# Attention of a hybrid encoder step: the sample's tile as the seventh query tile instead of the first

## The chip, the cores and the metric

The program runs on one core of a Trainium2 chip. The metric is the device time of one execution in microseconds (us), from start to end of the program. All data are fp32.

## What is computed

One inference step of two layers for two requests that share weights: a prompt of 2048 positions with no past, and a sample of 64 positions behind a cached past of 1024. Layer 0 runs latent attention and an mLSTM side by side, layer 1 a gated DeltaNet. Only the attention of layer 0 is touched here. Cut to what matters:

```
q = einsum('btc,chd->bthd', rmsnorm(q_a, g_q_a), w_q_b)         # 8 heads, 64 + 32 rotary columns
kv = einsum('bsc,chd->bshd', concat(c_past, c_new), w_kv_b)
k, v = kv[..., :64] with the rotary key beside it, kv[..., 64:]
s = einsum('bqhd,bkhd->bhqk', q, k) * 96 ** -0.5
mask = (kpos // 64)[None, :] <= (qpos // 64)[:, None]
o = einsum('bhqk,bkhd->bqhd', softmax(where(mask, s, -inf)), v)
```

A query tile of the prompt is 128 positions; tile t sees the keys of tiles 0 to t. The sample is one tile of 64 queries that sees 1024 + 64 = 1088 keys.

## The kernel before

The program is a chain of phases with a barrier between them: `setup`, `project_a` (the input projection of layer 0), `attend`, `mlstm`, `project_c`, `local`, `recur`. `project_a` leaves queries, keys and values of both requests in scratch tensors in HBM (`qT`, `kT`, `v`; the past's are `pkT` and `pv`). `attend` reads them back.

**Buffers of `attend`.** `kT` is one tensor of 96 partitions x 8 heads x 2112 key columns, `v` has 17 key tiles. Both are shared: the sample's 1088 keys use columns 1024 to 2111 and value tiles 8 to 16, which are the places of the prompt's key tiles 8 to 15 (key groups 2 and 3). A key group is 512 columns: `load_group(g)` (L866) loads 1.57 MB of keys and 1.05 MB of values. So groups 2 and 3 can only come when the sample's tile is done. Columns 0 to 1023 (groups 0 and 1) belong to the prompt alone. `load_s_keys(h)` (L862) brings one head of the sample's keys (0.39 MB of the past and 0.02 MB of new keys), and two DMAs bring the sample's values (2.10 and 0.13 MB). `load_q(k)` (L855) brings the queries of the k-th tile in the order, 0.39 MB, or 0.20 MB for the sample; two query buffers alternate, so from k = 2 on it waits until the scores of tile k - 2 are done.

**Order of the work.** `order` (L804) lists the tiles, and eight heads of each make the steps s = 0 to 135. One step on TensorE (PE), L974 to L991: `scores(s)` (L924) for this head; `turn` (L937), which transposes the probabilities of the head before, four key tiles to a group; `values` (L959), which multiplies the transposed probabilities of two heads with V, half of it in each of two steps; and 11 steps after a tile's first step `turn_back` (L971) for its output. VectorE (DVE) adds the mask (L1049, prompt tiles only), takes the row maximum (L1052, or L1055 and L1059 when the row has two pieces) and copies half of the transposed groups. ScalarE (ACT) takes the exponential (L1023) and copies the other half.

**Pieces.** The score buffer `ps` has room for two pieces of 1024 columns. A head with up to 8 key tiles has one piece, and the heads alternate between the two places, so the scores of head s + 1 can be made while head s is in its exponential. A head with 9 tiles or more (tiles 8 to 15, and the sample, whose 1088 keys are pieces of 1024 and 64) has two pieces that take both places: the scores of head s + 1 wait (L919) for the exponential of head s.

**Queues.** All loads of `attend` are issued by SyncE (SP) on one DMA queue, in program order; the gate rows (`gt`, 0.26 MB a tile) and the stores go out on GpSimd's (POOL) queue.

Of the kernel before, what the change touches and what calls it, by code (L numbers as in the profile page):

```python
# [31 lines left out]
NT = SEQ // P  # L32
NP = PAST // P
TS = NT
EPS = 1e-6
H, DN, DR, DV = 8, 64, 32, 64
# [18 lines left out]
def rows(t):  # L55
    return DEC if isinstance(t, int) and t == TS else P
# [706 lines left out]
def attend(nc, io, sc, K):  # L763


    with ExitStack() as ctx:
# [3 lines left out]
        def sem(name):  # L770
            return nc.alloc_semaphore("c_" + name)
# [28 lines left out]
        o_full, oT_out, o_back, o_out, den_own = (  # L800
            sem(n) for n in ("o_full", "oT_out", "o_back", "o_out", "den_own"))
        stored = [sem(f"stored{u}") for u in range(2)]

        order = [TS] + list(range(NT))  # L804
        N = H * len(order)
        keys = {t: (PAST + DEC if t == TS else (t + 1) * P) for t in order}
        tiles = {t: -(-keys[t] // P) for t in order}
# [5 lines left out]
        def at(t):  # L813
            return order.index(t)

        def head(s):
            return order[s // H], s % H
# [4 lines left out]
        for s in range(N):  # L822
            t, h = head(s)
# [29 lines left out]
        @block.sync  # L853
        def _(sp):
            def load_q(k):  # L855
                t = order[k]
                n = rows(t)
                if k >= 2:
                    sp.wait_ge(scored, piece_no[(k - 1) * H - 1, pieces[order[k - 2]] - 1])
                sp.dma_start(q[k % 2][:, :, :n], sc["qT"][:, :, t * P:t * P + n]).then_inc(q_in[k % 2], 16)  # L860

            def load_s_keys(h):  # L862
                sp.dma_start(kT[:, h, PAST:2 * PAST], sc["pkT"][:, h, :]).then_inc(s_keys_in[h], 16)
                sp.dma_start(kT[:, h, 2 * PAST:], sc["kT"][:, h, SEQ:SEQ + DEC]).then_inc(s_keys_in[h], 16)

            def load_group(g):  # L866
                sp.dma_start(kT[:, :, g * 512:(g + 1) * 512],
                             sc["kT"][:, :, g * 512:(g + 1) * 512]).then_inc(keys_in[g], 16)
                sp.dma_start(v[:, 4 * g:4 * g + 4, :], sc["v"][g * 512:(g + 1) * 512, :].rearrange(
                    "(t p) n -> p t n", p=P)).then_inc(vals_in[g], 16)  # L870

            load_q(0)
            load_s_keys(0)
            load_s_keys(1)
            sp.dma_start(v[:, NP:2 * NP, :], sc["pv"].rearrange("(t p) n -> p t n", p=P)).then_inc(s_vals_in, 16)
            sp.dma_start(v[:DEC, 2 * NP, :], sc["v"][SEQ:SEQ + DEC, :]).then_inc(s_vals_in, 16)
            for h in range(2, H):
                load_s_keys(h)
            load_q(1)
            load_group(0)  # L880
            load_group(1)
            for k in range(2, len(order)):
                load_q(k)
                if k == 2:
                    sp.wait_ge(o_full, 1)
                    load_group(2)
                    load_group(3)

# [1986 lines left out]
def build(nc, io):  # L2875
# [5 lines left out]
    with ExitStack() as ctx:  # L2881
# [29 lines left out]
        with ExitStack() as first:  # L2911
            keep(first, {"cs": [P, T1, DR], "g_kv": [P, KVL], "g_mout": [P, MH * MV], "b_if": [P, 8], "mif": [P, T1, 8]})
            K["b_i"], K["b_f"] = K["b_if"][:, 0:4], K["b_if"][:, 4:8]
            for n in ("g_kv", "g_mout"):
                K[n] = K[n][:, :]
            run(setup, project_a, attend, mlstm)
# [44 lines left out]
```

## Time and profile before

| | us |
|---|---|
| runs shown, median of 3 | 4053.11 |
| lowest and highest of them | 4046.92, 4058.23 |
| the profiled execution | 4049.58 |
| its span, first to last instruction | 4047.7 |
| first matmul of `attend`, us from the span's start | 1128.0 |
| first matmul of its second, third and fourth tile (prompt tiles 0, 1, 2) | 1182.6, 1199.9, 1218.4 |
| last scores of `attend` start | 1801.3 |

PE is busy in 94% of the span, DVE in 42%, ACT in 27%. A busy PE in these records is not a PE at its peak: matmuls are pipelined and their records overlap. The page also gives the TensorE clock that was granted, in tenths of full speed; full is 2.4 GHz, and the other level is 1.2 GHz. Over the whole span the mean is 0.951.

### The profile page before, as it was taken

Reading aid. Unit: us, or ns where it says so; the run is one execution under the profiler, and the core shown is the slowest. Engines: PE = TensorE matmul, PEld = TensorE weight load, DVE = VectorE, ACT = ScalarE, POOL = GpSimd, SP = SyncE. Lnnn points to the kernel's source line nnn. Section 1 sums busy time; section 2 is a strip of 40 time slices with the busy share of each in tenths; the row PEclk is TensorE's granted clock in tenths of the full one; section 3 lists DMA queues with packets and bytes.
Section 4 is the critical chain, followed back from the end, with each engine's and each line's share of the span. In section 5 each row is a group of like instructions: output and inputs, shape, how many; then the busy total and the mean of one; then the engine's idle time right before and its main releaser. Section 6 shows DMA issues by size and latency. Waiting matters only on the chain. (4 is left out here: it accounts for less than half of the span.)

```text
span 4047.7 us, 46479 instructions
## 1 busy us (share of the span) xinstructions
PE 3789.4 (94%) x17509; PEld 2187.4 (54%) x17509; DVE 1692.5 (42%) x2925; ACT 1089.3 (27%) x2792; POOL 402.0 (10%) x553
## 2 busy tenths in 40 slices
PE   6899999999979999998999499999999988799998
PEld 3455555555445555555555255545444448766665
DVE  2122222122135555544444154343344336577784
ACT  0211111111124444432121222223132235422222
POOL 0000000000000000000000010000000001344442
PEclk9899999999959999997999699999999998799999
DMA  5621221221071000004221511111111128955652
GB/s 179 230 63 59 73 70 55 64 76 51 27 185 49 25 22 19 10 11 152 96 92 57 214 41 52 48 52 60 44 55 37 50 68 232 260 140 156 179 145 80
DMA packets 346000, 362.15 MB, mean 89 GB/s; under 512 B 128227, under 2 KB 270094, under 8 KB 343630
## 3 DMA queue, kind: packets, MB, share of 16 engines
q1 hardware_dynamic: 311094, 322.28, 26.3%
q0 software_dynamic: 6880, 23.73, 1.9%
q10 hardware_dynamic: 27832, 13.52, 1.3%
q8 instruction: 125, 2.05, 0.2%
q14 instruction: 69, 0.57, 0.0%
HBM read 231.45 MB, written 128.01 MB: 89 GB/s over the span
## 5 line engine op out<-in xcount | busy, mean ns | idle before, releaser
L506 PE MATMUL a_bank<-a_w_in,a_hT 128*128 128x512 f32 (+5 forms) x2176 | 780.4, 515 | 2.2 <-ACT a_hT L596 2.2
L1813 PE MATMUL d_bank<-d_hT,d_w_in 128*128 128x512 f32 (+1 forms) x1920 | 725.8, 534 | 27.1 <-ACT d_hT L1861 22.5
L506 PEld LDWEIGHTS a_bank<-a_w_in,a_hT 128*128 128x128 f32 (+1 forms) x2176 | 383.8, 188 | 374.3 <-issue 325.1
L1813 PEld LDWEIGHTS d_bank<-d_hT,d_w_in 128*128 128x128 f32 x1920 | 338.1, 194 | 377.0 <-issue 372.1
L924 PE MATMUL c_ps<-c_kT,c_q 96*128 96x512 f32 (+5 forms) x688 | 306.0, 579 | 23.5 <-DMA c_kT<-scratch_kT 16.2
L1819 PE MATMUL d_bank<-d_w_in,d_hT 128*128 128x512 f32 (+3 forms) x816 | 272.3, 484 | 0.0
L2609 PE MATMUL r_bank<-k_w_next,r_mixT 128*128 128x512 f32 (+1 forms) x544 | 252.6, 615 | 2.1 <-ACT r_mixT L2667 2.1
L1931 DVE SCALAR_TENSOR_TENSOR d_cv<-d_xb,k_wconv,d_cv 128x512 f32<-128x512 f32 (+1 forms) x360 | 237.0, 658 | 12.8
L1327 PE MATMUL m_bank<-m_w_out,m_mixT 128*128 128x512 f32 (+1 forms) x544 | 237.3, 594 | 0.7 <-ACT m_mixT L1415 0.7
L1929 DVE TENSOR_SCALAR d_cv<-d_xb,k_wconv 128x512 f32<-128x512 f32 (+1 forms) x120 | 52.9, 441 | 402.7 <-ACT d_xb L1872 392.3
L1055 DVE TENSOR_REDUCE c_part<-c_ps 128x1 f32<-128x1024 f32 (+9 forms) x144 | 137.7, 960 | 190.4 <-PE c_ps L924 188.0
L924 PEld LDWEIGHTS c_ps<-c_kT,c_q 96*128 96x128 f32 (+1 forms) x688 | 125.2, 199 | 157.0 <-issue 133.4
L937 PE MATMUL c_pst<-k_consts,c_prob 128*128 128x128 f32 (+1 forms) x1160 | 199.9, 289 | 10.0 <-DVE c_probT L1000 6.0
L959 PE MATMUL c_pso<-c_probT,c_v 128*64 128x128 f32 (+1 forms) x2320 | 205.3, 293 | 0.2 <-DVE c_probT L1000 0.2
L1023 ACT ACTIVATE c_prob<-c_ps,c_negmax 128x1024 f32<-128x1024 f32 (+8 forms) x208 | 176.8, 851 | 91.9 <-DVE c_negmax L1059 48.6
L1819 PEld LDWEIGHTS d_bank<-d_w_in,d_hT 128*128 128x128 f32 (+1 forms) x816 | 133.9, 193 | 122.5 <-issue 122.0
L1007 ACT ACTIVATE c_probT<-c_pst 128x512 f32<-128x512 f32 (+3 forms) x172 | 94.0, 547 | 322.9 <-PE c_pst L937 322.7
L937 PEld LDWEIGHTS c_pst<-k_consts,c_prob 128*128 128x128 f32 (+1 forms) x1160 | 134.7, 147 | 83.2 <-issue 51.5
L1327 PEld LDWEIGHTS m_bank<-m_w_out,m_mixT 128*128 128x128 f32 (+1 forms) x544 | 100.7, 188 | 125.0 <-issue 125.0
L2609 PEld LDWEIGHTS r_bank<-k_w_next,r_mixT 128*128 128x128 f32 (+1 forms) x544 | 99.9, 190 | 118.3 <-issue 113.9
L1875 ACT ACTIVATE d_xb<-d_cv 128x512 f32<-128x512 f32 (+1 forms) x120 | 66.6, 555 | 356.1 <-DVE d_cv L1931 356.1
L1872 ACT ACTIVATE d_xb<-d_bank 128x512 f32<-128x512 f32 (+1 forms) x120 | 62.6, 522 | 356.5 <-PE d_bank L1813 349.2
(364 smaller groups left out, 4415.0 us busy)
## 6 DMA issues: line engine op xcount, KB each, us to landing
k_n_kv<-scratch_qkv SPq DMA_DIRECT2D x17, 1024.0 KB, 5.1
scratch_qkv<-d_ts SPq DMA_DIRECT2D x64, 256.0 KB, 2.3
a_w_ada<-in_c_w_ada SPq DMA_DIRECT2D x16, 768.0 KB
d_w_in<-in_c_w_in SPq DMA_DIRECT2D x6, 2048.0 KB, 13.2
l_kT<-scratch_g_kT SPq DMA_DIRECT2D x17, 512.0 KB, 5.3
l_qT<-scratch_g_qT SPq DMA_DIRECT2D x17, 512.0 KB, 5.9
k_n_kT<-scratch_g_kT SPq DMA_DIRECT2D x17, 512.0 KB, 5.7
r_qT<-scratch_g_qT SPq DMA_DIRECT2D x17, 512.0 KB, 8.3
```

Source lines behind the costliest of these rows:

```text
L506: mm = nc.tensor.matmul(o[:n, 0:w], hT[u][:, k, :n], w_in[:, k, c0:c0 + w], start=(k == 0), stop=(k == KD - 1))
L924: mm = nc.tensor.matmul(ps[:n, o:o + b - a], q[k % 2][:, h, :n], kT[:, h, col0[t] + a:col0[t] + b], start=True, stop=True)
L937: mm = nc.tensor.transpose(pst[c % 2][:w, j % 4, :n], prob[s % 2][:n, j * P:j * P + w], ident[:n, :n])
L959: mm = nc.tensor.matmul(pso[k % 2][u * DV:(u + 1) * DV, h0 // 2, :n], v[:w, col0[t] // P + j, (h0 + u) * DV:(h0 + u + 1) * DV], probT[(2 * ...
L1007: return nc.scalar.activation(out, src, ACT.Copy)
L1023: nc.scalar.activation(prob[s % 2][:n, c0:c1], ps[:n, o:o + c1 - c0], ACT.Exp, bias=negmax[:n, s % 2:s % 2 + 1], accum_out=sums[at(t) % 2] ...
L1055: nc.vector.tensor_reduce(part[:n, s % 2, i:i + 1], ps[:n, o:o + c1 - c0], AXX, ALU.max).then_inc(part_max, 1)
L1327: mm = nc.tensor.matmul(o[:n, :], mixT[:, k, :n], w_out[:, k, half * 512:(half + 1) * 512], start=(k == 0), stop=(k == KD - 1))
L1813: mm = nc.tensor.matmul(o[:, 0:w.w], w_in[:, k, w.a * P:(w.a + 1) * P], hT[w.r % 2][:, k, 0:w.w], start=(k == 0), stop=(k == KD - 1))
L1819: mm = nc.tensor.matmul(o[:n, 0:width], hT[w.r % 2][:, k, w.a * P:w.a * P + n], w_in[:, k, c0:c0 + width], start=(k == 0), stop=(k == KD - 1))
L1931: ins = nc.vector.scalar_tensor_tensor(cv[:, 0:w.w], xb[u][:, j:j + w.w], tap[j], cv[:, 0:w.w], ALU.mult, ALU.add)
L2609: mm = nc.tensor.matmul(o[:n, :], mixT[:, k, :n], w_out[:, k, half * 512:(half + 1) * 512], start=(k == 0), stop=(k == KD - 1))
```

## The change

The tile order becomes 0, 1, 2, 3, 4, 5, sample, 6, 7, ..., 15. The loads at the start follow that order: queries of tile 0, key group 0, queries of tile 1, key group 1, and then the sample's eight heads of keys and its values. Groups 2 and 3 are loaded when the output of the sample's tile is complete (`o_full` of the seventh tile instead of the first), behind the queries of the ninth tile in the order. No computation is added or taken away.

```diff
-        order = [TS] + list(range(NT))
+
+        order = list(range(6)) + [TS] + list(range(6, NT))
...
             load_q(0)
-            load_s_keys(0)
-            load_s_keys(1)
+            load_group(0)
+            load_q(1)
+            load_group(1)
+            for h in range(H):
+                load_s_keys(h)
             sp.dma_start(v[:, NP:2 * NP, :], sc["pv"].rearrange("(t p) n -> p t n", p=P)).then_inc(s_vals_in, 16)
             sp.dma_start(v[:DEC, 2 * NP, :], sc["v"][SEQ:SEQ + DEC, :]).then_inc(s_vals_in, 16)
-            for h in range(2, H):
-                load_s_keys(h)
-            load_q(1)
-            load_group(0)
-            load_group(1)
             for k in range(2, len(order)):
                 load_q(k)
-                if k == 2:
-                    sp.wait_ge(o_full, 1)
+                if k == at(TS) + 2:
+                    sp.wait_ge(o_full, at(TS) + 1)
                     load_group(2)
                     load_group(3)
```

On SP's queue at the start of `attend` (`c_q` are queries, `c_kT` keys, `c_v` values; `scratch_pkT` and `scratch_pv` are the past's) there stood before:

```order
L860 DMA c_q<-scratch_qT 96x8x64
L863 DMA c_kT<-scratch_pkT 96x1024
L864 DMA c_kT<-scratch_kT 96x64
L863 DMA c_kT<-scratch_pkT 96x1024
L864 DMA c_kT<-scratch_kT 96x64
L875 DMA c_v<-scratch_pv 128x8x512
L876 DMA c_v<-scratch_v 64x512
```

and now stands:

```order
L861 DMA c_q<-scratch_qT 96x8x128
L868 DMA c_kT<-scratch_kT 96x8x512
L870 DMA c_v<-scratch_v 128x4x512
L861 DMA c_q<-scratch_qT 96x8x128
L868 DMA c_kT<-scratch_kT 96x8x512
L870 DMA c_v<-scratch_v 128x4x512
L864 DMA c_kT<-scratch_pkT 96x1024
```

The queries of the third tile, which were issued behind groups 0 and 1, and long after them (its buffer's tile had to be scored first), are now issued behind the sample's loads. This is the end of the first batch on SP's queue now:

```order
L864 DMA c_kT<-scratch_pkT 96x1024
L865 DMA c_kT<-scratch_kT 96x64
L879 DMA c_v<-scratch_pv 128x8x512
L880 DMA c_v<-scratch_v 64x512
L861 DMA c_q<-scratch_qT 96x8x128 x4
L861 DMA c_q<-scratch_qT 96x8x64
L861 DMA c_q<-scratch_qT 96x8x128 x2
```

The first of the four behind L880 is the third tile's; what moved ahead of it is 5.6 MB of the sample's keys and values.

On PE, the first heads of `attend` before (scores L924, transposes L937):

```order
L924 MATMUL c_ps<-c_kT,c_q 64x512 x2
L924 MATMUL c_ps<-c_kT,c_q 64x64
L924 MATMUL c_ps<-c_kT,c_q 64x512 x2
L924 MATMUL c_ps<-c_kT,c_q 64x64
L937 MATMUL c_pst<-k_consts,c_prob 128x64 x8
```

and now, where the sample's tile comes between tile 5 and tile 6 (scores L923, transposes L936, values L958):

```order
L923 MATMUL c_ps<-c_kT,c_q 128x512
L923 MATMUL c_ps<-c_kT,c_q 128x256
L936 MATMUL c_pst<-k_consts,c_prob 128x128 x4
L958 MATMUL c_pso<-c_probT,c_v 64x128 x2
L936 MATMUL c_pst<-k_consts,c_prob 128x128 x2
L958 MATMUL c_pso<-c_probT,c_v 64x128 x4
L923 MATMUL c_ps<-c_kT,c_q 64x512 x2
L923 MATMUL c_ps<-c_kT,c_q 64x64
L936 MATMUL c_pst<-k_consts,c_prob 128x128 x4
L958 MATMUL c_pso<-c_probT,c_v 64x128 x2
```

The sample's first scores now stand behind tile 5's last, and among tile 5's remaining transposes and values.

## Rows read from the trace of the kernel before

**Rows 1.** The page: span, and the granted clock in 40 slices.
```profile
span 4047.7 us, 46479 instructions
PEclk9899999999959999997999699999999998799999
```

**Rows 2.** Busy time by stretch of `attend`: sample, tiles 0, 1, 2 (columns first).
```profile
core 0: us, PE busy (x) PEld busy (x) DVE busy (x) ACT busy (x) POOL busy (x), PEclk, DMA share, GB/s
...
1128.00:1183.00 55.00, 49.15 (x205) 23.95 (x205) 15.20 (x34) 14.95 (x43) 0.00 (x0) 0.50 0.79 193
1183.00:1200.00 17.00, 15.15 (x101) 10.48 (x100) 7.53 (x25) 5.03 (x21) 1.11 (x2) 0.50 0.47 102
1200.00:1218.00 18.00, 16.66 (x59) 9.60 (x59) 8.39 (x23) 6.02 (x21) 1.09 (x2) 0.50 1.03 267
1218.00:1228.50 10.50, 10.38 (x34) 5.33 (x31) 3.51 (x9) 2.97 (x10) 0.00 (x0) 0.50 0.17 43
1228.60:1240.00 11.40, 9.33 (x62) 5.17 (x61) 6.42 (x15) 5.24 (x14) 1.08 (x2) 1.00 0.22 54
```

**Rows 3.** Timeline, start of `attend` (start us, us, engine, what, idle before).
```profile
1119.11 0.68 SPq L860 DMA_DIRECT2D c_q<-scratch_qT  x1
...
1128.02 3.89 PE L924 MATMUL c_ps<-c_kT,c_q 96*64 96x512 f32 x6 [16.22 <-DMA c_kT<-scratch_kT]
...
1131.73 1.35 DVE L1055 TENSOR_REDUCE c_part<-c_ps 64x1 f32<-64x1024 f32 x2 [17.34 <-PE c_ps L924]
...
1133.29 1.11 ACT L1023 ACTIVATE c_prob<-c_ps,c_negmax 64x1024 f32<-64x1024 f32 x1 [20.96 <-DVE c_negmax L1059]
...
1134.63 3.86 PE L924 MATMUL c_ps<-c_kT,c_q 96*64 96x512 f32 x6 [2.73 <-ACT c_prob L1023]
...
1182.55 0.80 PE L924 MATMUL c_ps<-c_kT,c_q 96*128 96x128 f32 x2
```

**Rows 4.** Timeline of PE, tiles 0 to 2; and what one line's instructions waited for.
```profile
1193.92 0.64 PE L924 MATMUL c_ps<-c_kT,c_q 96*128 96x128 f32 x2
...
1199.90 1.22 PE L924 MATMUL c_ps<-c_kT,c_q 96*128 96x256 f32 x2
...
1218.35 1.65 PE L924 MATMUL c_ps<-c_kT,c_q 96*128 96x384 f32 x2
...
  DMA c_q<-scratch_qT: 0.5, 1
```

**Rows 5.** SP's issues, DMA issues (KB, us to landing), and one stretch as in rows 2.
```profile
1146.29 5.36 SPq L869 DMA_DIRECT2D c_v<-scratch_v  x1
...
c_v<-scratch_v SPq DMA_DIRECT2D x1, 1024.0 KB, 22.2
...
1190.90 0.56 SPq L867 DMA_DIRECT2D c_kT<-scratch_kT  x1
...
c_kT<-scratch_kT SPq DMA_DIRECT2D x1, 1536.0 KB, 10.2
...
c_q<-scratch_qT SPq DMA_DIRECT2D x1, 384.0 KB, 4.0
...
1160.00:1170.00 10.00, 9.82 (x51) 5.08 (x51) 2.25 (x6) 3.81 (x11) 0.00 (x0) 0.50 0.77 196
```

**Rows 6.** Timeline, prompt tile 8: nine key tiles, two pieces, full clock.
```profile
1373.72 2.21 PE L924 MATMUL c_ps<-c_kT,c_q 96*128 96x512 f32 x6
...
1375.74 1.23 DVE L1055 TENSOR_REDUCE c_part<-c_ps 128x1 f32<-128x1024 f32 x1 [1.81 <-PE c_ps L924]
...
1378.98 2.21 PE L924 MATMUL c_ps<-c_kT,c_q 96*128 96x512 f32 x6 [0.85 <-ACT c_prob L1023]
...
1396.45 1.88 PE L924 MATMUL c_ps<-c_kT,c_q 96*128 96x512 f32 x4
```

**Rows 7.** As rows 2: a stretch of tile 3, and two of `local`.
```profile
1245.60:1249.10 3.50, 2.17 (x18) 1.23 (x17) 1.33 (x3) 2.30 (x6) 0.00 (x0) 1.00 0.00 0
3348.30:3351.60 3.30, 2.32 (x21) 2.16 (x21) 2.47 (x5) 1.03 (x2) 0.63 (x1) 1.00 0.67 225
3351.70:3355.00 3.30, 3.30 (x18) 3.30 (x17) 0.00 (x0) 1.45 (x6) 0.00 (x0) 0.50 0.81 164
```

## The prediction, made before the changed kernel ran

> **What bounds the kernel now.** I read the page first: the span and the slices of the granted clock [rows 1]. One slice of `attend` stands at 5 where its neighbours stand at 9. The busy times by stretch then show what that slice is [rows 2]: through the sample's tile, tiles 0 and 1 and the first 10 us of tile 2 the clock is 0.50 (1.2 GHz), and from 1228.6 it is 1.00 (2.4 GHz). PE had stood idle for 16.2 us before its first matmul, waiting for keys [rows 3]. It then had 55 us of the sample's work without getting the full clock back, and got it in tile 2. The timeline of the start [rows 3] shows what a head of the sample is made of. Scores start at 1128.02, DVE's maximum at 1131.73, the exponential at 1133.29, the next head's scores at 1134.63. The next scores need the exponential, since both places of the score buffer are taken. So this is a loop of 6.6 us, of which the 3.71 us to DVE's start are PE at half clock; the whole tile takes 1182.55 - 1128.02 = 54.5 us, 6.8 a head. The landings [rows 5] show the second resource: SP's queue carries the first batch, 11.4 MB, from 1119.1 until the last piece lands at 1146.29 + 22.2 = 1168.5, which is 0.231 MB/us. The stretch before 1170 still shows a DMA share of 0.77.
>
> The change moves 54.5 us of half-clock work to a place where the clock is full, and puts 5.6 MB of loads ahead of the third tile's queries. I count up to the first scores of tile 2, which come after the sample's tile before and ahead of it now, and then add the sample's tile where it now stands.
>
> **Start.** Now the first matmul needs the queries of tile 0 and all of key group 0. A key group that was issued into an empty queue landed 10.2 us after its issue at 1190.90 [rows 5]. Here it stands behind 0.39 MB of queries, 1.7 us at 0.231, with 0.5 MB of gate rows on POOL's queue beside it, at most 2.2 us. Issued at about 1119.7 it lands between 1131.6 and 1133.8; I take 1132.5, against 1128.0 before: 4.5 us later. The clock has fallen in both.
>
> **Tiles 0 and 1 at half clock.** Tile 0 took 17.35 us before (1182.55 to 1199.90), but its first steps carried the sample's transposes and values. Its last four steps took 1199.90 - 1193.92 = 6.0 us [rows 4], so eight take 12, and 12.5 with the empty pipeline at the start. Tile 1 took 18.4 us, 0.5 of it a wait for queries [rows 4]; I take 18. PE would be ready for tile 2 at 1132.5 + 12.5 + 18 = 1163. The values of group 0 (1.05 MB, 4.5 us after its keys, so 1137) are first needed at step 3, about 1138, and group 1 only by tile 4: both are covered.
>
> **The third tile's queries.** Their DMA is the next in SP's queue behind everything else. Its wait, for tile 0's scores, is met by 1145, and SP was done with issuing the first batch at 1151.7 before [rows 5], 17 us ahead of the drain. So it is not late in issuing, but it is last in the queue. The batch is 11.6 MB now (tile 0's queries are 0.20 MB more than the sample's), with these queries 12.0 MB. At 0.231 MB/us that is 52 us from 1119.1, and the larger gate row adds 0.6: 1171.7, and I take 1172. In an idle queue such a load takes 4.0 us [rows 5]. PE waits 9 us for it, and the 4.5 us of the late start vanish in that wait: tile 2 starts at 1172 however fast tiles 0 and 1 are. Before, it started at 1218.35. To here the changed kernel is 46.3 us ahead. The rate is the unknown: at 0.267 MB/us, the rate of the stretch 1200 to 1218 [rows 2], the queries land at 1164; at 0.196, the rate of the last stretch, which is idle at its end [rows 5], at 1180.
>
> The Trainium skill (DMA: Bandwidth & Descriptors, Specifications) gives a core about 358 GB/s of HBM. By that the 12.0 MB would take 33.5 us and be there by 1153, the 9 us wait would be nothing, and the sum below would be that of the first rival. The trace disagrees: the first batch came at 231 GB/s, with a DMA share of 0.77 in its last, partly idle stretch.
>
> **The sample's tile at full clock.** Tile 8 has the same two pieces at full clock [rows 6]: DVE starts 2.02 us after the scores, and scores follow scores after 5.26 us. The sample has no mask, and 64 columns in its second piece. From DVE's start to the next scores it took 1134.63 - 1131.73 = 2.90 us, on engines whose clock does not fall. So a head takes 2.02 + 2.90 = 4.92 us. PE's own work, 6.8 us at half clock at most, is below that at full clock, and what is left of tile 5's transposes and values fits into the slack. Eight heads are 39.4 us. The turn-back of the tile before falls into these steps; in tile 8 the four steps up to 1396.45 took 22.7 us, 1.7 more than four loops of 5.26, and some of that is queueing. I take 1.6: 41.0 us in all, bounds 39.4 and 44 (eight steps of tile 8's kind with its turn-back). What the sample leaves over for tile 6's steps (9 transposes and values of 64 columns a head) is no more than what tile 5 left there before (6 of 128).
>
> **Groups 2 and 3** now wait for the sample's output, three steps into tile 6. Tile 8 comes 13 steps of over 4 us later, 50 us, and the two groups are 5.2 MB, 23 us at 0.231. Queued behind SP's wait are the queries of tile 8, with the same 50 us. I cost this at nothing; without that cover tile 8 would wait. The end of `attend`, and all that follows, keeps its order.
>
> **Sum.** -46.3 + 41.0 = -5.3 us against the profiled 4049.58, so 4044.3. That execution stands 3.5 us below the median of 4053.11; carried over, the forecast is 4047.8 us. I assume that the clock rises about 10 us into tile 2, as before, since the work from there on is the same; 3 us earlier or later moves the sum by 1 us. Its own range is 4041 to 4055.
>
> **Rivals.**
> *The queries are not late.* Either the queue drains faster or PE reaches tile 2 later by itself. Then the tile starts at PE's 1163, and the sum is 1163 - 1218.35 + 41 = -14.3: 4038.8. For it: 267 GB/s in one stretch. Against it: the very same 11.4 MB took until 1168.5.
> *The clock falls in the sample's tile, and the change makes the kernel slower.* The place is the sample's eight heads, now between tiles 5 and 6. PE has work there for some 3.4 us (half of 6.8) out of 4.9. What the rows say of such stretches is mixed [rows 7]: in tile 3, at full clock, a stretch with PE busy for 2.17 us of 3.50 kept the full clock, in `local` one with 2.32 of 3.30 was followed by half clock. And once it is low, the sample's work does not bring it back: it did not in 55 us [rows 2]. Then the tile costs 54.5 + 1.6 = 56 us and tile 6 starts at half clock, about 3 us more until it rises: -46.3 + 59 = +12.7, 4065.8. It decides against the change if the fall comes in the first three heads (each head at half clock costs 1.9 us, and 5.3 are there to lose). Against it: no stretch of tiles 3 to 8 fell.
> *The clock rises late.* The wait of 9 us before tile 2 is an idle PE, and the full clock could come only in tile 4. Tiles 2 and 3 then stay at half clock for some 35 us, at which a quarter to a third more time is needed than at full clock: +10, so +5 and 4058. Against it: tile 2's own heads, which raised it before, have no idle time in them.
> *That it does not do what it says*, that is, the first matmul waits for far more than group 0: no, SP's order puts nothing else ahead.
>
> **How the numbers follow.** Forecast 0.68, queries in time 0.12, clock falls 0.12, clock rises late 0.08. About 0.3% of the time, 12 us, is what a measurement of this kernel can tell from no change. Faster by more: the first rival and a little of the forecast's own tail, 0.14. Slower by more: the clock that falls, and a little of the late rise, 0.13. Within: 0.73. The range takes in the first rival's 4038.8 and goes up to the late rise and halfway into the fall: 4037 to 4064.
>
> **What would show it.** In the changed profile: the first scores at about 1132; 128-column scores at half clock; a wait of PE for queries before tile 2's scores, ending near 1172; the full clock from about 1182; the sample's scores 4.9 us apart, clock 1.00; no wait for keys at tile 8. The forecast is wrong if tile 2 starts more than 5 us from 1172, if the sample's heads are 6.8 us apart, or if the clock has another fall in `attend`.

## The result and the profile after

The changed kernel takes 4059.72 us, the median of 12 runs (4050.12 to 4069.17), against 4050.48 us for the kernel before in 12 runs beside it (4042.78 to 4058.23). The ratio is 1.0026, with a 95% interval of 1.0017 to 1.0035: it is slower by 7 to 14 us. The forecast was 5.3 us faster, and no measurable change. The median lies inside the stated 4037 to 4064 us, since that range reached halfway into the rival with the fallen clock, and outside the 4041 to 4055 of the sum itself. What came is the second rival: the clock fell in the sample's tile.

The page of the changed kernel, the slices of the granted clock, beside [rows 1]:

```profile
PEclk9999999999968999997999599999999998799999
```

The dip in `attend` is shallower at its start (6 for 5) but goes on into the next slice (8). Stretches of the changed kernel: tiles 0 and 1 with the wait for queries, tile 2 up to the rise and behind it, the sample up to the fall (two stretches), its rest, tile 6 up to the rise and behind it. Columns as in [rows 2].

```profile
core 0: us, PE busy (x) PEld busy (x) DVE busy (x) ACT busy (x) POOL busy (x), PEclk, DMA share, GB/s
1132.30:1173.00 40.70, 25.99 (x95) 15.57 (x95) 13.51 (x42) 10.66 (x41) 1.08 (x2) 0.50 1.05 253
1173.00:1189.00 16.00, 15.42 (x53) 8.48 (x54) 5.54 (x14) 4.37 (x12) 0.00 (x0) 0.50 0.00 1
1189.10:1194.70 5.60, 5.07 (x35) 2.84 (x34) 4.32 (x10) 2.43 (x8) 1.07 (x2) 1.00 0.39 90
1264.80:1281.20 16.40, 14.00 (x88) 6.77 (x83) 5.72 (x14) 6.60 (x18) 0.00 (x0) 1.00 0.10 24
1281.30:1284.60 3.30, 1.98 (x30) 1.50 (x29) 1.75 (x4) 2.20 (x7) 0.00 (x0) 1.00 0.00 0
1284.70:1314.00 29.30, 28.72 (x137) 14.94 (x137) 9.41 (x21) 7.80 (x23) 1.11 (x2) 0.50 0.12 31
1314.00:1325.50 11.50, 11.50 (x49) 6.38 (x48) 3.32 (x6) 2.24 (x5) 0.00 (x0) 0.50 0.02 3
1325.70:1349.00 23.30, 22.47 (x164) 13.76 (x162) 12.91 (x22) 9.98 (x19) 1.12 (x2) 1.00 0.79 194
```

The timeline of the same kernel shows the start, the wait for the third tile's queries, and the place of the fall (start us, us, engine, what, idle before):

```profile
1132.30 1.22 PE L923 MATMUL c_ps<-c_kT,c_q 96*128 96x128 f32 x4 [22.51 <-DMA c_kT<-scratch_kT]
...
1172.97 1.65 PE L923 MATMUL c_ps<-c_kT,c_q 96*128 96x384 f32 x2 [11.15 <-DMA c_q<-scratch_qT]
...
1279.29 2.02 PE L923 MATMUL c_ps<-c_kT,c_q 96*64 96x512 f32 x6 [0.38 <-ACT c_prob L1022]
...
1284.92 1.11 PE L970 MATMUL c_pso<-k_consts,c_oT 128*128 128x128 f32 x4 [1.64 <-ACT c_oT L1031]
1285.97 3.89 PE L923 MATMUL c_ps<-c_kT,c_q 96*64 96x512 f32 x6
```

The scores of one head of the sample take 2.02 us at 1279.29 and 3.89 us at 1285.97, which is their length in [rows 3]. Between the two PE waited 1.64 us for ScalarE's copy of tile 5's output, and then the turn-back already ran at half clock (1.11 us for four transposes). From there to 1325.6 the clock is 0.50.

The two profiled executions, piece by piece in us (first scores to first scores of the next tile, read from the timelines; the difference is after minus before):

| | before | after | difference |
|---|---|---|---|
| end of `project_a` on PE | 1111.8 | 1109.8 | -2.0 |
| from there to the first scores of `attend` | 16.2 | 22.5 | +6.3 |
| first scores to those of tile 2 (before: the sample's tile and tiles 0 and 1; after: tiles 0 and 1 and the wait for queries) | 90.3 | 40.7 | -49.7 |
| tile 2 | 20.6 | 21.8 | +1.2 |
| tiles 3, 4, 5 | 70.1 | 70.0 | -0.1 |
| sample, between tiles 5 and 6 | - | 49.2 | +49.2 |
| tile 6 | 30.7 | 35.7 | +5.0 |
| tiles 7 to 15 to the end of `attend` | | | 0.0 |
| end of `attend` on PE | 1816.6 | 1826.5 | +9.9 |

The phases behind it take 2.4 us more in this pair (spans 4047.7 and 4060.0). In the traces of the other kernels below that remainder lies anywhere between -5.3 and +1.9 us against the kernel before and does not follow the edits, so I read nothing from it.

### The profile page after: what moved, and what is told of

Its sections match the earlier page's. It is cut to its first block and busy times, and to the rows that moved or that the text cites. A ratio compares the mean times of both kernels' runs of the same rounds, so it can differ in the third digit from the quotient of the medians.

```text
span 4060.0 us, 46479 instructions
## 1 busy us (share of the span) xinstructions
PE 3792.9 (93%) x17509; PEld 2193.4 (54%) x17509; DVE 1691.8 (42%) x2925; ACT 1090.0 (27%) x2792; POOL 404.2 (10%) x553
## 5 line engine op out<-in xcount | busy, mean ns | idle before, releaser
L923 PE MATMUL c_ps<-c_kT,c_q 96*128 96x512 f32 (+5 forms) x688 | 302.1, 573 | 38.1 <-DMA c_kT<-scratch_kT 22.5
L1930 DVE SCALAR_TENSOR_TENSOR d_cv<-d_xb,k_wconv,d_cv 128x512 f32<-128x512 f32 (+1 forms) x360 | 236.9, 658 | 12.8
L923 PEld LDWEIGHTS c_ps<-c_kT,c_q 96*128 96x128 f32 (+1 forms) x688 | 124.8, 199 | 167.7 <-issue 127.0
L936 PE MATMUL c_pst<-k_consts,c_prob 128*128 128x128 f32 (+1 forms) x1160 | 200.1, 289 | 10.1 <-DVE c_probT L999 5.6
L958 PE MATMUL c_pso<-c_probT,c_v 128*64 128x128 f32 (+2 forms) x2320 | 205.5, 292 | 0.2 <-DVE c_probT L999 0.2
L1006 ACT ACTIVATE c_probT<-c_pst 128x512 f32<-128x512 f32 (+4 forms) x172 | 94.1, 547 | 322.9 <-PE c_pst L936 322.6
L936 PEld LDWEIGHTS c_pst<-k_consts,c_prob 128*128 128x128 f32 (+1 forms) x1160 | 134.5, 146 | 85.3 <-issue 53.6
```

The costliest lines, as they stand in the source:

```text
L923: mm = nc.tensor.matmul(ps[:n, o:o + b - a], q[k % 2][:, h, :n], kT[:, h, col0[t] + a:col0[t] + b], start=True, stop=True)
L936: mm = nc.tensor.transpose(pst[c % 2][:w, j % 4, :n], prob[s % 2][:n, j * P:j * P + w], ident[:n, :n])
L958: mm = nc.tensor.matmul(pso[k % 2][u * DV:(u + 1) * DV, h0 // 2, :n], v[:w, col0[t] // P + j, (h0 + u) * DV:(h0 + u + 1) * DV], probT[(2 * ...
L1006: return nc.scalar.activation(out, src, ACT.Copy)
L1930: ins = nc.vector.scalar_tensor_tensor(cv[:, 0:w.w], xb[u][:, j:j + w.w], tap[j], cv[:, 0:w.w], ALU.mult, ALU.add)
```

## Experiments

Unless said otherwise an edit is made to the changed kernel. All are compared with the kernel before; the changed kernel stands at 1.0026 [1.0017, 1.0035]. Gains in us are differences of medians, those against the changed kernel between different series (the kernel before had medians from 4048.06 to 4050.48 us in them); by the ratios the gains are 1 to 2.5 us smaller. Each kernel has one trace, and what it shows of the clock is one execution.

### 1. The third tile's queries ahead of the sample's loads

```diff
             load_group(1)
+            load_q(2)
             for h in range(H):
                 load_s_keys(h)
```

> The changed kernel with one load moved: the queries of the third tile (prompt tile 2) go onto SP's queue behind key group 1 and ahead of the sample's 5.6 MB. Theory: in the changed kernel PE stood idle 11.2 us before tile 2 for these queries alone, and this idle time is on the path. Then tile 2 starts about 1162 instead of 1173, the sample's loads land around 1172, long before tile 5 ends, and the time falls by about 11 us to 4049 (ratio to the kernel before 0.9995). Rival: the time up to tile 2 is given back, because the clock rises at the same time of the run as before (1189) and not with tile 2's work; then tiles 2 and 3 get more half-clock steps and no more than 5 us are won, 4055 to 4060.

Measured: 4046.09 us, ratio 0.9996 [0.9988, 1.0005], 13.6 us below the changed kernel. In its timeline SP waits for tile 0's scores before it goes on, and tile 2 has no wait left: its first scores come at 1164.5, 18.2 us after tile 1's.

```profile
1130.88 4.38 SPq L870 DMA_DIRECT2D c_v<-scratch_v  x1
1144.71 0.58 SPq L861 DMA_DIRECT2D c_q<-scratch_qT  x1
```

The first theory holds: the 11 us were on the path. Counted from the end of `project_a`, tile 2 starts 10.8 us earlier than in the changed kernel's trace, and `attend` ends 13.3 us earlier. The clock rose at 1184.8, 20.3 us into tile 2 and not 16 us as in the changed kernel or 10 as before, which gave 1.6 us back. The other 4.1 us are a later fall: it comes at 1283.8, with the sixth head instead of in the fourth, so that the sample takes 45.8 us instead of 49.2 and tile 6 35.0 instead of 35.7. The full clock came back at 1300.9 in the sample's last head, and was gone again from 1304.3 to 1314.5. Whether the moved load has a part in the later fall is not shown; experiment 3 shows that the place differs between executions of the same work.

### 2. Does more work on PE keep the clock? Doubled transposes

```diff
-                for j in range(4 * g, min(4 * g + 4, tiles[t])):
+                for _ in range(2 if t == TS else 1):
+                    for j in range(4 * g, min(4 * g + 4, tiles[t])):
```

> The changed kernel, with each transpose of the sample's probabilities made twice into the same place (the result is the same; 72 more transposes of 64 columns, 0.5 us a head at full clock). Theory: the clock fell in the sample's fourth head because PE had too little to do beside the exponential's loop of 4.85 us; with more work it stays at full clock, all eight heads stay at 4.8 to 4.9 us apart except the one with the turn-back (6.7), the tile takes 41 us instead of 49.2 and tile 6 30.7 instead of 35.7: 13 us less, 4047 (ratio 0.999). Rival: what PE does in the tile has no part in the fall (it comes from the position, or by chance); then the clock falls as before and the extra work at half clock costs 0.5 to 1 us a head: 4060 to 4066.

Measured: 4060.88 us, ratio 1.0027 [1.0016, 1.0039]. The clock fell at 1283.3, in the fourth head again, and the tile took 52.2 us. The rival's number came out, and doubled transposes are no cure.

### 3. Tripled transposes in one head only

```diff
-                for j in range(4 * g, min(4 * g + 4, tiles[t])):
+                for _ in range(3 if t == TS and h == 2 else 1):
+                    for j in range(4 * g, min(4 * g + 4, tiles[t])):
```

> The changed kernel, with the transposes of the sample's third head alone made three times (same result); they run in the step that ends in the turn-back of tile 5, where PE stood idle 1.64 us just before the clock fell. If this one step makes the fall: no fall, as in the kernel with all heads' transposes doubled, 13 us less than the changed kernel, 4047. If the whole tile has too little work: the clock falls in another head, later, and less than 13 us are won, in the mean of the runs 4050 to 4058. If the work has no part in it: 4060.

Measured: 4055.43 us (4043.05 to 4061.83 in 12 runs), ratio 1.0012 [1.0002, 1.0022]. In the profiled execution the clock fell at 1277.5, in the third head, before the step with the added transposes and the turn-back had begun (its scores start at 1283.8). Up to the fall this execution ran the changed kernel's work, and lost the clock one head earlier; the tile and tile 6 together took 89.4 us, 4.5 more than there. The median is 4 us lower all the same, in the range that was expected if the fall came later, but the trace does not show that mechanism. So single executions differ in where the clock falls, and this fall had no turn-back in its tile before it.

### 4. The kernel before, with doubled transposes

The diff of experiment 2, made to the kernel before.

> The kernel before (sample's tile first), with the sample's transposes doubled. Theory, if PE's work decides over the clock: at half clock the sample's heads then have PE busy without a gap (6.8 us of loop and work, plus 0.9), so the clock comes back inside the sample's tile, after four heads or so, and the tile takes some 45 to 50 us instead of 54.5, tiles 0 to 2 run at full clock: 4035 to 4045 (ratio 0.996 to 0.999). Rival: the sample's matmuls of 64 columns do not count enough however dense they are; then the clock stays low to tile 2 and each of eight heads costs 0.5 to 0.9 us more: 4055 to 4058 (ratio 1.001 to 1.002).

Measured: 4054.23 us, ratio 1.0011 [1.0001, 1.0022], the rival's ratio, with the time 0.8 us below its 4055. The sample's tile took 58.6 us. Its stretches up to, in and behind a short return of the clock:

```profile
1127.20:1174.00 46.80, 41.98 (x186) 21.76 (x187) 11.33 (x25) 10.97 (x32) 0.00 (x0) 0.50 0.90 222
1174.30:1177.50 3.20, 3.00 (x37) 2.21 (x35) 2.04 (x5) 1.25 (x2) 0.00 (x0) 1.00 0.03 5
1177.70:1222.90 45.20, 41.31 (x213) 25.97 (x213) 17.83 (x52) 13.97 (x52) 2.20 (x4) 0.50 0.63 155
```

The full clock came in the sample's tile and was gone 3.4 us later, though PE's records cover 3.00 of the 3.20 us. Added transposes are not needed for such a return. The traces of two kernels whose sample's tile has no added work show it as well. In experiment 6 it comes in the seventh head. In experiment 11, where the sample's tile comes first, it comes in the third, behind a stretch with PE busy for 12.69 of 16.80 us. The first row is experiment 6's, the other two are experiment 11's:

```profile
1298.10:1301.40 3.30, 2.54 (x29) 1.75 (x28) 2.04 (x5) 1.78 (x5) 0.00 (x0) 1.00 0.01 2
...
1126.40:1143.20 16.80, 12.69 (x27) 4.59 (x27) 3.32 (x7) 3.48 (x10) 0.00 (x0) 0.50 1.05 292
1143.40:1146.60 3.20, 1.32 (x11) 0.83 (x11) 1.93 (x5) 1.88 (x5) 0.00 (x0) 1.00 1.11 221
```

So the clock can come up in the sample's tile, and in these traces it did not stay.

### 5. Transposes as ordinary matmuls

```diff
+                    if t == TS:
+                        mm = nc.tensor.matmul(pst[c % 2][:w, j % 4, :n], prob[s % 2][:n, j * P:j * P + w], ident[:n, :n],
+                                              start=True, stop=True)
```

> The changed kernel, with the sample's transposes made as ordinary fp32 matmuls against the identity (same result, four passes instead of the transposes' one). Doubled transposes did not keep the clock. Theory now: the fall in the sample's tile comes from too little work on PE, and transposes do not hold the clock, matmuls do; then this tile stays at full clock, its heads 4.85 to 5.1 us apart (41 to 43 us in all), tile 6 takes 30.7: about 11 us less than the changed kernel, 4049. Rival A: the sample's heads fall whatever PE does between the scores, since the idle time comes from the turn-back's wait: then the clock falls in the step of the turn-back as before, and the extra passes at half clock cost up to 1 us a head: 4062 to 4068. Rival B: the fall is an accident of single executions: the heads would show no fall in some kernels of the same tile, whatever the work.

Measured: 4079.15 us, ratio 1.0086 [1.0070, 1.0101]. It lies above all the numbers that were expected: the tile took 63.7 us (nine transposes at half clock take 4.4 us now), tile 6 37.9. But it is the clearest look at a fall, which came in the third head, at 1284.3. The stretch right before it:

```profile
1280.90:1284.20 3.30, 3.30 (x31) 2.69 (x30) 1.95 (x5) 0.78 (x2) 0.00 (x0) 1.00 0.00 0
```

PE's records leave no gap in it, so a full busy share in the records did not mean here that the clock held. The records are also longer than the columns that they move: four transposes, done as eight passes of 64 columns, are 1.10 us of records at full clock. The 512-column passes of experiment 7 (45 records in 18.90 us) take about two cycles a column at 2.4 GHz, and by that the eight passes would be 0.43 us of streaming, which is an estimate.

### 6. The turn-back one step later

```diff
             for s in STEPS:
                 if s < N:
                     scores(s)
+                if s >= 12 and (s - 12) % H == 0:
+                    turn_back((s - 12) // H)
...
-                k = (s - 11) // H
-                if s >= 11 and s == H * k + 11:
-                    turn_back(k)
```

> The changed kernel, with each tile's turn-back moved on PE from the end of step 8k + 11 to behind the scores of step 8k + 12, where ScalarE's copy is ready; PE then no longer idles for it. In the changed kernel this idle time was 1.64 us in the sample's tile just before the clock fell, and 0.6 to 1.6 us in each other tile. If the idle time makes the fall: the sample's heads stay 4.85 us apart, no fall, 13 us less; and each of the 17 tiles gains 0.5 to 1.4 us besides, 10 to 20 us: 4027 to 4037. If the sample's work is too thin even without the idle time: the clock still falls, some heads later, and only the tiles' 10 to 20 us are won: 4040 to 4050. If VectorE's output step becomes late for the next head's maximum, the idle time only moves: 4060.

Measured: 4044.13 us, ratio 0.9992 [0.9983, 1.0001], 15.6 us below the changed kernel. The number of the second case came out; the fall came earlier and not some heads later. In its profile the clock falls at 1274.2, 15.0 us into the tile (19.8 in the changed kernel), without any turn-back of this tile ahead of it:

```profile
1259.20:1274.00 14.80, 12.40 (x83) 6.25 (x80) 5.74 (x14) 6.62 (x18) 0.00 (x0) 1.00 0.09 25
1274.30:1297.90 23.60, 23.42 (x109) 11.87 (x108) 7.47 (x16) 6.35 (x18) 1.11 (x2) 0.50 0.09 24
```

The gain is in the turn-backs' own waits: in the changed kernel's trace PE stood idle 16.1 us in all before its 17 turn-backs, here 0.9 us. Tile 7 takes 32.8 us instead of 34.0, tile 14 62.11 instead of 62.65. With experiment 3 this shows that the turn-back's idle time is not needed for a fall; whether it was what timed the fall in the changed kernel's trace stays open.

### 7. The kernel before at full clock from the start

Made to the kernel before:

```diff
+            for _ in range(24):
+                nc.tensor.matmul(pst[0][:, :, :], K["consts"][:, 0, :], K["consts"][:, 0:4, :], start=True, stop=True)
             for s in STEPS:
```

> The kernel before (sample's tile first), with 24 matmuls of 512 columns on constants put on PE ahead of the first scores, where it waits for keys (20 us at full clock, written to a bank that is overwritten later). It measures what the half clock at the start of the attention costs. Theory: PE is at full clock when the first scores come, at 1128 to 1140 (if the fill takes longer than the wait, up to 10 us late); the clock then falls in the sample's tile within a few heads as it did in the changed kernel, and again comes back only in tile 2: the time is within 5 us of the kernel before, or slower by the late start, 4045 to 4058. Rival: with the full clock granted, the sample's tile at the first place keeps it; then its heads are 4.85 us apart, tiles 0 and 1 run at full clock, and 15 to 25 us are won: 4025 to 4035.

Measured: 4060.63 us, ratio 1.0030 [1.0019, 1.0040], above the first case's 4058 and far from the rival's 4035. The filling ran to 1142.5, 14.5 us past the first scores of the kernel before. The clock was up from 1123.4, and:

```profile
1123.50:1142.40 18.90, 18.90 (x45) 8.17 (x43) 0.00 (x0) 0.00 (x0) 0.00 (x0) 1.00 1.04 277
1142.50:1147.20 4.70, 2.06 (x7) 0.74 (x6) 1.49 (x3) 1.16 (x3) 0.00 (x0) 1.00 1.10 238
1147.30:1184.00 36.70, 33.68 (x135) 16.07 (x136) 9.74 (x22) 9.88 (x30) 0.00 (x0) 0.50 0.58 136
```

it was gone after the sample's first head. The sample's tile lost the full clock at the first place as well. But that head has nothing beside it on PE, which was busy for 2.06 of 4.70 us, so this fall had idle time before it and does not show by itself that the later heads would have lost the clock. They did not bring it back until 1184.8, and then not to stay.

### 8. Both edits: early queries and late turn-back

The diffs of experiments 1 and 6 together.

> The changed kernel with both edits: the third tile's queries ahead of the sample's loads (won 13 us alone) and the turn-back one step later. If the two are independent, their gains add: with a turn-back that is worth 13 to 30 us, 4015 to 4033. If the clock's fall decides and its place shifts with the start, the sum differs from the two gains by up to the 13 us of the fall.

Measured: 4029.45 us in 5 runs (4016.76 to 4032.24), ratio 0.9957 [0.9943, 0.9970]. The gains add: 13.6 and 15.6 from 4059.7 make 4030.5. Its profiled execution, the fastest of the five and 12.7 us below their median, has the sample's loop as it was forecast, eight heads in 39.2 us at full clock. It also had the full clock from 1157.4 on, in tile 1 already, and tile 2 took 15.5 us (23.3 in experiment 1):

```profile
1244.20:1283.40 39.20, 32.82 (x253) 18.01 (x250) 16.80 (x39) 16.43 (x46) 1.11 (x2) 1.00 0.12 32
1283.80:1293.90 10.10, 10.10 (x43) 5.32 (x43) 2.93 (x6) 1.55 (x4) 0.00 (x0) 0.50 0.01 2
```

Here the clock falls only when tile 6 begins. PE's records cover 84% of this stretch, which kept the clock, and 100% of the 3.30 us of experiment 5, right behind which it fell.

### 9. A wide matmul in each head of the sample

```diff
+                if t == TS and g == 0:
+                    nc.tensor.matmul(pst[c % 2][:, :, :], ident, K["consts"][:, 0:4, :], start=True, stop=True)
```

> The changed kernel, with one matmul of 512 columns on constants per head of the sample, ahead of its transposes, into the bank that these then overwrite (0.85 us at full clock). Doubled or four-pass transposes of 64 columns did not keep the clock; their records are long (0.11 us each) but their array time is short. Theory: what counts is how much of the time the array streams columns, and a wide matmul adds most. Then the clock stays full through the sample's tile: heads 4.85 to 5.1 us apart, 41 to 43 us in all, tile 6 30.7 us, and the time falls by 11 to 13 us from the changed kernel's 4060 to 4047 to 4050. Rival: the fall has nothing to do with PE's load in the tile; it comes at the fourth or fifth head as in all variants so far, and each head at half clock costs up to 1.7 us more: 4062 to 4068.

Measured: 4054.94 us in 7 runs, ratio 1.0035 [1.0019, 1.0051]. The profiled execution shows what was expected, the full clock through the sample's tile (44.1 us) and tile 6 (31.4):

```profile
1268.50:1312.60 44.10, 40.09 (x268) 20.11 (x264) 17.46 (x39) 15.86 (x46) 1.11 (x2) 1.00 0.12 30
1312.60:1344.00 31.40, 30.57 (x221) 18.58 (x221) 16.78 (x29) 13.26 (x26) 1.12 (x2) 1.00 0.61 149
```

The median lies 5 us above the 4047 to 4050 that were expected. The seven times stand in two groups: 4050.0, 4051.0, 4054.4, 4054.9 with a mean clock of 0.954 to 0.956, and 4065.8, 4067.7, 4068.0 with 0.951 to 0.952. Their means lie 14.6 us apart, near the 13.2 us that the fall cost in the changed kernel's trace. The second group may be executions in which the clock fell in spite of the filler; only one execution has a trace, so that is a guess. Seven times are few, and the kernel before, in 17 runs beside them, spreads over 12 us by itself. The ratio's own interval does not separate this kernel from the changed one.

### 10. The filler on top of both edits

The diffs of experiments 1, 6 and 9 together.

> The kernel with the third tile's queries early and the turn-back late, with the same wide matmul per head of the sample. That kernel's times lie between 4017 and 4032 (median 4029), and its profiled execution, one of the fast ones, showed no fall in the sample's tile. If the spread comes from executions in which the clock falls there, the wide matmul takes the slow ones away: median 4015 to 4020, spread under 8 us. If the spread has another origin (the phases behind the attention), the median stays at 4025 to 4032.

Measured: 4026.62 us in 6 runs, ratio 0.9951 [0.9933, 0.9969]. The times are 4018.2, 4018.5, 4022.0 and 4031.3, 4033.2, 4037.6, again two groups. The expected 4015 to 4020 for the median did not come, nor the spread under 8 us, and the median is not told apart from experiment 8's 4029.45. In the profiled execution (one of the slower) the clock held for seven heads and fell in the last, at 1288.1:

```profile
1249.50:1288.00 38.50, 35.35 (x232) 17.71 (x228) 15.51 (x35) 14.20 (x41) 1.12 (x2) 1.00 0.10 24
1288.20:1301.70 13.50, 13.50 (x50) 6.28 (x48) 3.61 (x7) 1.98 (x6) 0.00 (x0) 0.50 0.12 29
```

So the wide matmul is not safe against the fall. That it makes it later or rarer is not shown: experiment 9's trace has no fall in the sample's tile, but neither has experiment 8's, without the filler, and there is one trace of each.

### 11. The kernel before, with the late turn-back alone

The diff of experiment 6, made to the kernel before.

> The kernel before (sample's tile first) with the late turn-back alone. It tells what the order of the tiles is worth once the turn-back is out of the way. In the changed kernel the late turn-back won 15.6 us (4059.7 to 4044.1). If that gain is the 17 tiles' idle time, it is the same here: 4034 to 4037. If part of it came from the clock in the sample's tile, it is less here: 4037 to 4042. Against the 4029 of the kernel with both edits the sample's place would then be worth 5 to 13 us, where the other two edits go with it.

Measured: 4034.94 us, ratio 0.9972 [0.9963, 0.9981], 13.1 us below the kernel before. The expected 4034 to 4037, for a gain from the turn-backs' waits alone, came out, and the late turn-back is worth about the same with either order: 15.6 and 13.1 us by the medians, 14 and 11 by the ratios. There tile 2 waits for its queries too, since PE comes earlier to them:

```profile
1219.48 1.65 PE L924 MATMUL c_ps<-c_kT,c_q 96*128 96x384 f32 x2 [4.87 <-DMA c_q<-scratch_qT]
```

Against it, the new order with early queries is 5.5 us faster (4029.45), which the two intervals, [0.9943, 0.9970] and [0.9963, 0.9981], just fail to separate. The wait of 4.87 us for queries is in that difference, so it does not tell what the order of the tiles is worth by itself; the late turn-back in the old order with that load moved as well was not run.

### 12. Both edits, and twelve matmuls ahead of the first scores

The diffs of experiments 1 and 6, and that of experiment 7 with 12 in the place of 24.

> The kernel with the third tile's queries early and the turn-back late, with 12 matmuls of 512 columns on constants ahead of the first scores (24 of them ran 14 us past the arrival of the keys). If tiles 0 and 1 at half clock cost something that full clock gives back: their 26.8 us become 22 to 24 and the time falls by 3 to 5 us, to 4025. If the clock falls again in tile 0, whose heads leave PE mostly idle: no gain, 4029 to 4032. The twelve should end at about 1131 and not delay the first scores at 1132 to 1135.

Measured: 4024.42 us in 6 runs (4018.36 to 4028.64), ratio 0.9944 [0.9932, 0.9956]. Tiles 0 and 1 took 26.2 us for 26.9 in experiment 8. Its profiled execution has the clock up at the start, down for tile 1, and down again from the sample's third head on:

```profile
1122.60:1136.00 13.40, 9.90 (x28) 4.42 (x26) 1.09 (x4) 0.61 (x3) 0.00 (x0) 1.00 1.02 249
1136.20:1156.50 20.30, 18.29 (x67) 11.29 (x67) 9.78 (x31) 7.49 (x30) 0.00 (x0) 0.50 1.07 245
1242.00:1252.00 10.00, 8.30 (x56) 4.21 (x53) 3.75 (x9) 4.86 (x13) 0.00 (x0) 1.00 0.14 37
1252.30:1294.40 42.10, 41.59 (x199) 21.23 (x197) 13.47 (x30) 11.91 (x34) 1.11 (x2) 0.50 0.09 22
```

The filler brings 0.7 us in tiles 0 and 1, where 3 to 5 had been expected. The median is near the expected 4025, but not told apart from experiment 8's. From tile 2 on the two kernels are the same: one execution kept the clock through the sample's tile, the other lost it in the third head, and 13.1 us lie between their sample's tiles. Both are faster than both kernels of the study, by some 20 to 35 us.

## Why the prediction was wrong

**Start.** First scores forecast at 1132.5, measured 1132.30. The agreement is luck: in the profiled execution `project_a` ended 2.0 us earlier than before, and from there the wait was 6.3 us longer, not 4.5. The first key group landed 14.4 us after its issue, where the forecast had 11.9 to 14.1 and took 12.8.

**Tiles 0 and 1.** Tile 0 took 11.2 us (12.5 forecast), tile 1 18.3 without its wait (18 forecast). Together they are right within a microsecond.

**The third tile's queries.** Forecast: tile 2 starts at 1172, after a wait of 9 us. Measured: 1172.97, after 11.15 us. That these queries come last, and what bytes they wait for, was right. The rate was a little lower than 0.231 MB/us: from the first issue, at 1117.08, the 12.0 MB took 55.9 us, 0.215 MB/us, against 52 and 0.6 forecast, and the earlier end of `project_a` hid 2.0 us of that. Experiment 1 shows that this wait was on the path. The rate is not even either. While PE waited, the trace has (columns as in [rows 2]):

```profile
1164.00:1166.00 2.00, 0.00 (x0) 0.00 (x0) 0.00 (x0) 0.00 (x0) 0.00 (x0) 0.50 1.03 385
1168.00:1170.00 2.00, 0.00 (x0) 0.00 (x0) 0.00 (x0) 0.00 (x0) 0.00 (x0) 0.50 1.17 178
```

An estimate by the 358 GB/s that the Trainium skill (DMA: Bandwidth & Descriptors, Specifications) gives as a core's limit would have had the queries there by 1153. The trace disagrees: the stretch of tiles 0 and 1 moved 253 GB/s in the mean, at a DMA share of 1.05.

Up to tile 2 the changed kernel stood 45.4 us ahead of the kernel before, where the forecast said 46.3.

**The rise in tile 2.** Forecast at about 10 us into the tile, measured 16. It cost 1.2 us; the forecast had 1 us for every 3.

**The sample's tile: the step that failed.** The loop was right: the first three heads are 4.83, 4.85 and 4.85 us apart for the 4.92 forecast, and in experiment 8 eight heads took 39.2 us. What failed was the assumption that the full clock would last, which I had put above the rival by 0.68 to 0.12. The clock fell in the fourth head (the traces of the changed kernel and of seven of its nine variants have a fall in this tile). The tile took 49.2 us for 41.0, and tile 6, whose first two heads took 6.4 and 5.9 us instead of 3.5 and 3.6, cost 5.0 us more. Forecast -5.3; add 8.2, 5.0, 1.2 and 0.9, and the pair's +9.9 at the end of `attend` is there. The rival had priced a fall for all eight heads at +12.7 against the kernel before, and the 12 runs say +10.5 by the ratio. Its line that the fall decides "if it comes in the first three heads" does not follow from its own prices: 1.9 us a head and 3 us for tile 6 outweigh 5.3 us from two heads at half clock on, and the four and more heads that came were enough.

The reading behind the error: I had held PE's 3.4 of 4.9 us against a stretch of tile 3 with 2.17 of 3.50 [rows 7], and called the evidence mixed. Those busy times are lengths of records, and they do not tell the two apart: the last stretch before the fall has 1.98 of 3.30 us, the same share as that stretch of tile 3, which kept the clock, and experiment 5 has a fall behind 3.30 us without a gap. Nor were the two rows alike, since tile 3's operations have 128 columns and more and the sample's own have 64; whether that decides is not shown. A warning was also in [rows 2]: 55 us of the sample's work had not brought the clock back, tile 2 did so in 10. I used that only for what happens once the clock is low, and not as a sign that this tile might lose it. As a rule it is too strong as well, since experiments 4, 6 and 11 have short returns of the clock in this tile.

**The late rise**, the third rival, did not come, but its price was too low: tile 2 takes 15.5 us at full clock (experiment 8) and 23.3 with 20.3 of them at half clock (experiment 1), half as much again and not a quarter to a third.

**Groups 2 and 3** cost nothing, as forecast: tile 8 starts 34.02 us after tile 7, in both kernels.

What stays open is why the chip lowers the clock in this tile, and why some executions of the same work keep it. Narrow transposes, doubled or tripled, and narrow matmuls did not keep it. A wide matmul stood in one trace that kept it and in one that kept it for seven of eight heads, but one trace without it (experiment 8) kept it too. The single execution plays a part: experiment 3's execution lost the clock before its edit came into play, and experiments 8 and 12 part ways over the same work. A sample's tile whose heads alternate with a prompt tile's, which would fill the loop with real work, was not tried.

## What to carry to other kernels

Moving work out of a half-clock stretch gains only if the clock stays up where the work goes: look at what the work did to the clock where it stood, and not only at its new neighbours. When loads are put in a new order, write down which small load is now last in the queue, and by bytes and the queue's measured rate when it lands; that gave the 11 us wait to within 2 us, and one line removed it. A gain as large as any other in the study, 11 to 16 us, lay in neither order of the tiles, but in waits of 0.5 to 1.6 us before the turn-back of each of 17 tiles.

## What I had not expected of the hardware

The granted clock fell from 2.4 to 1.2 GHz right behind a stretch in which PE's records left no gap: 3.30 of 3.30 us in experiment 5. It came back to full in the middle of the sample's tile and left again 3.4 us later in experiment 4, and in experiment 11 it came back behind a stretch with PE busy for only 12.69 of 16.80 us. And the same work can keep the clock in one execution and lose it in another: the sample's tile took 39.2 us in experiment 8 and 52.4 us in experiment 12.
